# The state-space states of a hybrid encoder's mixer are turned back on VectorE, in place of GpSimd

## The chip, the cores and the metric

The kernel runs on one core of a Trainium2 chip, as one launch. The metric is the device time of that launch in microseconds, the median of several executions; lower is better. The engines of the core are TensorE (PE in the profile), VectorE (DVE), ScalarE (ACT), GpSimd (POOL) and SyncE (SP). They run on their own instruction streams and meet at semaphores.

## The reference, cut to what matters

Two layers over 512 positions of width 1024. Each layer is a half-step SwiGLU network, a mixer of three parallel head groups, and a second SwiGLU network, with a norm before and after each. The change lies in group B of the mixer, a diagonal complex state-space layer (16 groups of 16 channels, 64 complex states each):

```python
m = hybrid_mixer(rms_norm(h, g[2]), ...)        # A: windowed attention, B: s5_mixer, C: forgetting attention
# s5_mixer: h[s] = a * h[s-1] + bu[s], a and h complex, per group and state
_, _, h_re, h_im = lax.associative_scan(_complex_affine_combine, (a_re, a_im, bu_re, bu_im), axis=1)
y = einsum('gcp,bsgp->bsgc', c_re, h_re) - einsum('gcp,bsgp->bsgc', c_im, h_im)
y = gelu(y + d_skip * u);  y = y * sigmoid(y @ glu_w + glu_b)
```

## The kernel before

All matrix products of the networks and projections are done as three float32r products (high by high, high by low, low by high), so TensorE has most of the work. ScalarE rounds each weight tile to its high part, VectorE subtracts to get the low part.

**How the state-space layer is computed.** The 512 positions are 64 chunks of 8. A product with a matrix `vmat` gives each chunk's own contribution to the complex state (`ssm_in`, 128 partitions x 512 columns for the real and as many for the imaginary part: two groups by 64 states on the partitions, 8 such tiles by 64 chunks in the columns). The recurrence over chunks has a complex factor. The kernel takes out its rotation: it multiplies the contributions by a cosine and sine table `rotc` (`ssm_turn`, line 1978: four products and two sums on VectorE, from PSUM into `rot`), so that a scan with the real factor `dec` is left for each part (`ssm_scan`, line 1989: two scans into `gst`). The scanned states are then turned back by the same table, into `hst`: four products of `gst` with `rotc` and two sums. In the kernel before GpSimd does these six operations (lines 2394 to 2399), once `sc_rdy` counts both scans, and then raises `hs_rdy`. Its instruction stream ahead of them issues the DMAs of `cmat` and `tmat`; behind them it waits for the output product's end (`o_mm`, `sy_mm`), sets ones in rows of `kf` and `qf`, and issues the DMAs of the forget rows.

**Who uses the states.** TensorE's `ssm_out` (line 936) waits for `hs_rdy` and multiplies `hst` with `cmat` in 64 small products (line 943), added in PSUM to what `ssm_direct` (line 924) put there. ScalarE's `ssm_evict` takes the sums out of PSUM behind both.

**The order around it** is written out by hand. The attention groups A and C are cut into 24 items (`ITEMS`, the first 8 of group A). TensorE, ScalarE and VectorE each run a loop over steps s, and every step has a fixed list. TensorE (from line 1083): at step 2 `ssm_direct`, at step 3 `ssm_out`, then `scores(s)`, a part of a projection, `attend(s-4)`, `turn(s-3)`, which transposes the probabilities of item s-3, and at step 3 the transposes of the value columns (`values(1)`). ScalarE: at step 3 `ssm_evict`, then `turned(s-3)`, the copy of the transposed probabilities, and `exps(s)`. VectorE (from line 2079): `maxes(s)` (a reduce, line 2002, and a small operation, line 2004), `norms(s-2)` (lines 2016, 2017 and 2019), at step 1 `value_columns` of the projection tile 9 (line 1941), at step 2 the low part of a weight tile (line 1677). `ssm_turn` and `ssm_scan` stand ahead of that loop. `scores(n)` waits until the exponentials of item n-2 are done.

All of this is done once for each of the two layers.

Of the kernel before, what the change touches and what calls it, by code (L numbers as in the profile page):

```python
# [11 lines left out]
ALU = mybir.AluOpType  # L12
# [186 lines left out]
def build(nc, x, norm_gains, ffn1_gate, ffn1_up, ffn1_down, w_in, swa_sinks, lam_re, lam_im, log_dt,  # L199
# [8 lines left out]
    with ExitStack() as ctx:  # L208
        def sb(name, shape, dt=F32):
            return ctx.enter_context(nc.sbuf_tensor(name, shape, dt))  # L210

        def sem(name):
            return ctx.enter_context(nc.semaphore(name))
# [33 lines left out]
        rotc = sb("rotc", [P, 2, ST, NCH])  # L247
# [68 lines left out]
        rot = sb("rot", [P, 4, SEQ])  # L316
        gst = sb("gst", [P, 2, SEQ])
        hst = sb("hst", [P, 2, SEQ])
# [117 lines left out]
        bu_mm = sem("ssm_input_multiplied")  # L436
        rot_rdy = sem("ssm_products_ready")
        sc_rdy = sem("ssm_scanned")
        hs_rdy = sem("ssm_states_ready")
        sy_mm = sem("ssm_output_multiplied")  # L440
        s_mm = sem("scores_ready")
        s_max = sem("score_max_ready")
# [118 lines left out]
        def _(pe):  # L561
# [303 lines left out]
            def mixer(l):  # L865
# [69 lines left out]

                def ssm_out():

                    pe.wait_ge(hs_rdy, l + 1)
                    for t in range(ST):
                        for ri in range(2):  # L940
                            for h in range(2):
                                r = slice(64 * h, 64 * h + 64)
                                mm = pe.matmul(ps[Y_BANK[h]][:, t * NCH + 1:(t + 1) * NCH], cmat[r, ri, t, :],
                                               hst[r, ri, t * NCH:(t + 1) * NCH - 1],
                                               start=False, stop=(ri == 1), skip_group_check=True)
                                if t == ST - 1 and ri == 1:
                                    mm.then_inc(sy_mm if h else o_mm, 1)
# [647 lines left out]
        def _(dve):  # L1595
            V = nc.vector
# [301 lines left out]
            def mixer(l):  # L1898
# [36 lines left out]
                def value_columns(m, v):  # L1935
                    complete(m)
                    if v:

                        dve.wait_ge(vt_mm, l * 3 + v)
                        dve.wait_ge(vs_mm, l + 1)  # L1940
                    V.tensor_tensor(vT[:, :], ps[bank_of(m)[0]][:, :], rstd[:, :], ALU.mult).then_inc(vt_rdy, 1)
                    free(m, vt_rdy, l * 3 + v + 1)
# [46 lines left out]
                def ssm_scan():  # L1989

                    dve.wait_ge(rot_rdy, l * 6 + 6)
                    for ri in range(2):
                        V.tensor_tensor_scan(gst[:, ri, :], dec[:, :, :].rearrange("p t c -> p (t c)"),
                                             rot[:, 2 * ri, :], 0.0, ALU.mult, ALU.add).then_inc(sc_rdy, 1)

                def maxes(n):

                    kind, j, h, i, keys = ITEMS[n]
                    b = n % PROBS
                    dve.wait_ge(s_mm, l * N_ITEMS + n + 1)  # L2000
                    if kind == "swa":
                        mlink(V.tensor_reduce(stat[:, b, 0:4], ps[S_BANK[n % 2]][:, :].rearrange("p (c k) -> p c k", k=P),
                                              AX.X, ALU.max, negate=True))
                        V.tensor_scalar(stat[:, b, 0:4], stat[:, b, 0:4], nsinks[:, l, j:j + 1], None, ALU.min).then_inc(s_max, 1)
                    else:
                        nk = len(keys) * P
                        V.tensor_reduce(stat[:, b, 0:1], ps[S_BANK[n % 2]][:, 0:nk], AX.X, ALU.max,
                                        negate=True).then_inc(s_max, 1)
# [70 lines left out]
                for s_ in range(N_ITEMS + LAG_N):  # L2079
                    if s_ < N_ITEMS:  # L2080
                        maxes(s_)
                    if s_ >= LAG_N:
                        norms(s_ - LAG_N)
                    if s_ in DONE_AT:
                        m = DONE_AT[s_]
                        if COLS[m][0][0] == "v":
                            value_columns(m, 1 + int(COLS[m][0][2]))
                        else:
                            fox_tile(m, [n_ for n_, _ in COLS if n_[:2] in ("kc", "qc")].index(COLS[m][0]))
                    if s_ in LOW_AT:  # L2090
                        u = units_of(LOW_AT[s_])[0]
                        low_unit(base + u, in_slot(u))
                    if s_ in GELU_AT:

                        T = GELU_AT.index(s_)
                        y, (a2, z) = u8[:, 8 * T:8 * T + 8, :].rearrange("p g c -> p (g c)"), gelu_tiles[T]
                        dve.wait_ge(y0_rdy, l * 2 + 2)
                        mlink(V.tensor_tensor(a2, y, y, ALU.mult))
                        mlink(V.tensor_scalar(a2, a2, 0.044715, 1.0, ALU.mult, ALU.add))
                        mlink(V.tensor_tensor(z, a2, y, ALU.mult))  # L2100

                        V.tensor_scalar(z, z, -25.0, None, ALU.max).then_inc(gl_v, 1)
                    if s_ - 2 in GELU_AT:
                        T = GELU_AT.index(s_ - 2)

                        dve.wait_ge(gl_a, l * 12 + 3 * T + 3)
                        y = u8[:, 8 * T:8 * T + 8, :].rearrange("p g c -> p (g c)")
                        V.tensor_tensor(y, y, gelu_tiles[T][1], ALU.mult).then_inc(gl_v, 1)
                    if s_ == GLU_AT + 1:

                        dve.wait_ge(gl_mm, l * 2 + 2)
                        for m in range(2):
                            V.tensor_scalar(gst[:, m, :], ps[GLU_BANK[m]][:, :],
                                            prm[:, bass.ds(R_GLUB + l * 2 + m, 1)], -40.0,
                                            ALU.add, ALU.max).then_inc(gl_lg, 1)
                    if s_ in (GLU_AT + 4, GLU_AT + 5):

                        m = s_ - GLU_AT - 4
                        dve.wait_ge(gl_a, l * 12 + 6 + (4, 6)[m])
                        V.tensor_tensor(yB[:, m, :].rearrange("p (c j) -> p j c", j=CL),  # L2120
                                        us[:, m, :].rearrange("p (j c) -> p j c", j=CL),
                                        gst[:, m, :].rearrange("p (j c) -> p j c", j=CL), ALU.mult).then_inc(gl_v, 1)
                    if s_ in ADD_AT:

                        d = ADD_AT[s_]
                        dve.wait_ge(b_sq, l * KD + d + 1)
                        if d in (1, 5):
                            if d == 5:
                                dve.wait_ge(b_mm, l * 4 + 1)
                            V.tensor_tensor(acc[:, :], sq[:, 0, :], sq[:, 1, :], ALU.add).then_inc(b_add, 1)  # L2130
                        else:
                            dve.wait_ge(b_add, l * 4 + d - 1)
                            V.tensor_tensor(acc[:, :], acc[:, :], sq[:, d % 2, :], ALU.add).then_inc(b_add, 1)
                    if s_ in XLO_AT:
                        x_tile_low(XLO_AT[s_])
                    if s_ in XHI_AT:
                        x_tile(XHI_AT[s_])
                    if s_ - 1 in OUT_SPLIT_AT:
                        i = OUT_SPLIT_AT[s_ - 1]
                        low_unit(l * U_LAYER + U_OUT + i, out_slot(i))  # L2140
# [73 lines left out]
        def _(pool):  # L2214
            G = nc.gpsimd

            def await_(semaphore, value):

                pool.wait_ge(semaphore, value)
                pool.sem_inc(pool_gate, 1)  # L2220
# [12 lines left out]
            def settle(ins):  # L2233

                n[0] += 1
                ins.then_inc(pool_c, 1)
                await_(pool_c, n[0])
# [136 lines left out]
            for l in range(DEPTH):  # L2374
# [13 lines left out]
                pool.dma_start(tmat[:, :, :].rearrange("p g m -> p (g m)"),  # L2388
                               ssm_t[l].rearrange("p g m -> p (g m)")).then_inc(mat_ld2, 16)

                await_(sc_rdy, (l + 1) * 2)
                C, S = (rotc[:, ri, :, :].rearrange("p t c -> p (t c)") for ri in range(2))
                im_s, im_c = rot[:, 1, :], rot[:, 3, :]
                G.tensor_tensor(hst[:, 0, :], gst[:, 0, :], C, ALU.mult)
                G.tensor_tensor(im_s, gst[:, 1, :], S, ALU.mult)
                G.tensor_tensor(hst[:, 1, :], gst[:, 0, :], S, ALU.mult)
                settle(G.tensor_tensor(im_c, gst[:, 1, :], C, ALU.mult))
                G.tensor_tensor(hst[:, 0, :], hst[:, 0, :], im_s, ALU.subtract)
                settle(G.tensor_tensor(hst[:, 1, :], hst[:, 1, :], im_c, ALU.add))
                pool.sem_inc(hs_rdy, 1)  # L2400

                await_(o_mm, l + 1)
                await_(sy_mm, l + 1)
                G.memset(kf[HD:HD + 2, :, :], 1.0)
# [37 lines left out]
DONE_AT = {1: 9, 3: 10, 6: 11, 9: 12, 12: 13, 18: 14}  # L2442
VALUES_AT = (None, 3, 19)

SSM_IN_AHEAD, TURN_AHEAD, SSM_OUT_AT = 7, 10, 3
XHI_AT = {18: 0, 19: 1, 20: 2, 21: 3, 23: 4, 24: 5}
XLO_AT = {19: 0, 20: 1, 21: 2, 22: 3, 24: 4, 25: 5}
# [23 lines left out]
```

## Time and profile before

| what | value |
|---|---|
| median of the executions | 1874.73 us (1874.67 to 1875.17) |
| the profiled execution's own time | 1874.11 us |
| its span, first to last instruction | 1872.3 us |
| TensorE busy | 1856.3 us (99%) |
| TensorE weight loads busy | 1534.4 us (82%) |
| VectorE busy | 986.5 us (53%) |
| ScalarE busy | 710.3 us (38%) |
| GpSimd busy | 202.3 us (11%) |
| TensorE's granted clock | 0.999 of full speed |

The span is shorter than the time because launch and end lie outside of it. A busy share is an average over the whole span; the mixers, the part in question, are the stretches of about 400 to 560 us and 1320 to 1480 us.

### The profile page before, as it was taken

Reading aid. Unit: us, or ns where it says so; the run is one execution under the profiler, and the core shown is the slowest. Engines: PE = TensorE matmul, PEld = TensorE weight load, DVE = VectorE, ACT = ScalarE, POOL = GpSimd, SP = SyncE. Lnnn points to the kernel's source line nnn. Section 1 sums busy time; section 2 is a strip of 40 time slices with the busy share of each in tenths; the row PEclk is TensorE's granted clock in tenths of the full one; section 3 lists DMA queues with packets and bytes.
Section 4 is the critical chain, followed back from the end, with each engine's and each line's share of the span. In section 5 each row is a group of like instructions: output and inputs, shape, how many; then the busy total and the mean of one; then the engine's idle time right before and its main releaser. Section 6 shows DMA issues by size and latency. Waiting matters only on the chain.

```text
span 1872.3 us, 25256 instructions
## 1 busy us (share of the span) xinstructions
PE 1856.3 (99%) x9480; PEld 1534.4 (82%) x9480; DVE 986.5 (53%) x1350; ACT 710.3 (38%) x1115; POOL 202.3 (11%) x420
## 2 busy tenths in 40 slices
PE   9999999999999999999999999999999999999998
PEld 7888888888678888888888888889886888888887
DVE  6664433387757544432476544325877574444323
ACT  5333332255755333322253333223666453333321
POOL 3832000013100000000047200000130000000000
PEclk9999999999999999999999999999999999999999
DMA  6335343343223333343333443333511313333331
GB/s 197 101 103 146 95 119 93 85 144 102 57 68 91 98 93 101 95 121 94 100 93 99 108 132 113 107 95 104 161 51 53 113 57 101 93 98 114 97 93 45
DMA packets 332013, 188.61 MB, mean 101 GB/s; under 512 B 7028, under 2 KB 327512, under 8 KB 330904
## 3 DMA queue, kind: packets, MB, share of 16 engines
q1 hardware_dynamic: 325992, 168.60, 31.3%
q0 software_dynamic: 5824, 18.79, 3.3%
q8 instruction: 57, 0.93, 0.2%
q14 instruction: 28, 0.23, 0.0%
q10 hardware_dynamic: 112, 0.05, 0.0%
HBM read 175.72 MB, written 11.67 MB: 100 GB/s over the span
## 4 chain that ended last, share of the span: by engine, by line
PE 96%; DVE 2%; ACT 2%; issue 0%; DVEq 0%; ACTq 0%
PE ps L595 19%; PE ps L597 18%; PE ps L596 18%; PE ps L804 8%; PE ps L805 8%; PE ps L806 8%; PE ps L652 2%; PE ps L654 2%; PE ps L659 2%; PE ps L990 1%; PE ps L764 1%; PE ps L763 1%; PE ps L765 1%; PE ps L625 1%; PE ps L636 1%; PE ps L627 1%
## 5 line engine op out<-in xcount | busy, mean ns | idle before, releaser
L1677 DVE TENSOR_TENSOR wl<-raw,wh 128x1024 fp32r<-128x1024 f32 (+1 forms) x260 | 344.4, 1325 | 729.3 <-ACT wh L1175 728.0
L595 PE MATMUL ps<-xh,wh 128*128 128x512 f32 x1536 | 606.1, 395 | 2.2 <-ACT vc L1398 2.2
L597 PE MATMUL ps<-xh,wl 128*128 128x512 f32 x1536 | 598.2, 389 | 0.0
L596 PE MATMUL ps<-xl,wh 128*128 128x512 f32 x1536 | 597.9, 389 | 0.0
L1175 ACT ACTIVATE wh<-raw 128x1024 fp32r<-128x1024 f32 (+1 forms) x260 | 295.8, 1139 | 621.4 <-PE ps L806 324.6
L595 PEld LDWEIGHTS ps<-xh,wh 128*128 128x128 f32 x1536 | 288.4, 188 | 66.1 <-issue 4.8
L597 PEld LDWEIGHTS ps<-xh,wl 128*128 128x128 f32 x1536 | 288.3, 188 | 60.5
L596 PEld LDWEIGHTS ps<-xl,wh 128*128 128x128 f32 x1536 | 288.5, 188 | 60.0 <-issue 1.9
L804 PE MATMUL ps<-Hh,wh 128*128 128x512 f32 x638 | 248.4, 389 | 0.0
L806 PE MATMUL ps<-Hh,wl 128*128 128x512 f32 x638 | 248.2, 389 | 0.0
L805 PE MATMUL ps<-Hl,wh 128*128 128x512 f32 x638 | 248.2, 389 | 0.0
L806 PEld LDWEIGHTS ps<-Hh,wl 128*128 128x128 f32 x638 | 119.7, 188 | 25.0
L804 PEld LDWEIGHTS ps<-Hh,wh 128*128 128x128 f32 x638 | 119.8, 188 | 24.8
L805 PEld LDWEIGHTS ps<-Hl,wh 128*128 128x128 f32 x638 | 119.8, 188 | 24.7
L1312 ACT ACTIVATE Hh<-full 128x512 fp32r<-128x512 f32 (+1 forms) x88 | 55.6, 632 | 164.5 <-DVE full L1787 164.5
L1308 ACT ACTIVATE sig<-sig 128x512 f32<-128x512 f32 x88 | 55.7, 633 | 142.2 <-DVE sig L1777 142.2
L1780 DVE TENSOR_TENSOR sig<-sig,rstd 128x512 f32<-128x512 f32 x88 | 61.6, 700 | 11.9 <-ACT sig L1308 4.7
L1794 DVE TENSOR_TENSOR Hl<-full,Hh 128x512 fp32r<-128x512 f32 (+1 forms) x88 | 60.0, 682 | 2.8 <-ACT Hh L1312 2.8
L1777 DVE TENSOR_TENSOR sig<-ps,rstd 128x512 f32<-128x512 f32 x88 | 60.2, 684 | 1.9 <-DVE full L1787 0.9
L1787 DVE TENSOR_TENSOR full<-ps,sig 128x512 f32<-128x512 f32 x88 | 60.1, 683 | 1.8 <-PE ps L597 1.4
L2377 POOL DMA_DIRECT2D vmat<-ssm_v x2 | 1.1, 542 | 502.8 <-PE ps L669 502.8
L2293 POOL MEMSET dskT<- 32x16 f32 x2 | 0.2, 106 | 460.7 <-PE ps L765 449.6
(390 smaller groups left out, 2020.0 us busy)
## 6 DMA issues: line engine op xcount, KB each, us to landing
raw<-in_ffn_gate SPq DMA_DIRECT2D x88, 512.0 KB, 3.8
raw<-in_ffn_up SPq DMA_DIRECT2D x88, 512.0 KB, 3.8
raw<-in_ffn_down SPq DMA_DIRECT2D x64, 704.0 KB, 4.5
raw<-in_w_in SPq DMA_DIRECT2D x28, 512.0 KB, 4.1
raw<-in_w_out SPq DMA_DIRECT2D x16, 512.0 KB, 3.6
xrow<-in_x SPq DMA_DIRECT2D x4, 512.0 KB, 7.2
ssm_t<-evict POOLq DMA_DIRECT2D x8, 256.0 KB, 3.6
ssm_v<-evict POOLq DMA_DIRECT2D x8, 256.0 KB, 3.5
```

The lines of the kernel that those rows point to most:

```text
L595: pe.matmul(bank, w_tile(True, slot, kw), xh[:, kx, :], start=first, stop=False)
L596: pe.matmul(bank, w_tile(True, slot, kw), xl[:, kx, :], start=False, stop=False)
L597: return pe.matmul(bank, w_tile(False, slot, kw), xh[:, kx, :], start=False, stop=last)
L804: pe.matmul(bank, wh[:, slot, k, :], Hh[:, f, :], start=(f == 0), stop=False)
L805: pe.matmul(bank, wh[:, slot, k, :], Hl[:, f, :], start=False, stop=False)
L806: mm = pe.matmul(bank, wl[:, slot, k, :], Hh[:, f, :], start=False, stop=(f == KF - 1))
L1175: act.activation(w_high(slot, k0, nk), raw[:, slot4, 0:nk - k0, :], ACT.Copy).then_inc(w_hi, 1)
L1677: V.tensor_tensor(w_low(slot, k0, nk), raw[:, slot4, 0:nk - k0, :], w_high(slot, k0, nk).bitcast(F32), ALU.subtract).then_inc(w_split, 1)
L1777: V.tensor_tensor(sig[:, 0, :], ps[2 * b][:, :], rstd[:, :], ALU.mult).then_inc(si_v, 1)
L1780: V.tensor_tensor(sig[:, 1, :], sig[:, 1, :], rstd[:, :], ALU.mult).then_inc(si_v, 1)
L1787: V.tensor_tensor(full[:, fb, :], ps[2 * b + 1][:, :], sig[:, 1, :], ALU.mult).then_inc(h_full, 1)
L1794: V.tensor_tensor(Hl[:, f_slice, :], full[:, b:b + 1, :], Hh[:, f_slice, :].bitcast(F32), ALU.subtract).then_inc(h_lo, 1)
```

## The change

The six operations leave GpSimd's stream. VectorE gets them as `ssm_states()`, placed at step 1 (`STATES_AT`) of its loop over the items, behind `maxes(1)` and ahead of the value columns. The inputs, the outputs, the intermediate tiles (`rot[:, 1]`, `rot[:, 3]`), shapes and types are the same. The four products count up `sc_rdy`, and VectorE waits for all four ahead of the two sums. The semaphore for TensorE is now raised by each of the two sums, so `ssm_out` waits for two counts in each layer. GpSimd's stream goes from the DMA issues of `cmat` and `tmat` straight to its wait for the output product.

```diff
@@ TensorE, ssm_out
-                    pe.wait_ge(hs_rdy, l + 1)
+                    pe.wait_ge(st_rdy, (l + 1) * 2)
@@ VectorE, mixer
+                def ssm_states():
+
+                    dve.wait_ge(sc_rdy, l * 6 + 2)
+                    C, S = (rotc[:, ri, :, :].rearrange("p t c -> p (t c)") for ri in range(2))
+                    for dst, ri, c in ((hst[:, 0, :], 0, C), (rot[:, 1, :], 1, S), (hst[:, 1, :], 0, S), (rot[:, 3, :], 1, C)):
+                        V.tensor_tensor(dst, gst[:, ri, :], c, ALU.mult).then_inc(sc_rdy, 1)
+                    dve.wait_ge(sc_rdy, l * 6 + 6)
+                    V.tensor_tensor(hst[:, 0, :], hst[:, 0, :], rot[:, 1, :], ALU.subtract).then_inc(st_rdy, 1)
+                    V.tensor_tensor(hst[:, 1, :], hst[:, 1, :], rot[:, 3, :], ALU.add).then_inc(st_rdy, 1)
@@ VectorE, the loop over the items
                 for s_ in range(N_ITEMS + LAG_N):
                     if s_ < N_ITEMS:
                         maxes(s_)
+                    if s_ == STATES_AT:
+                        ssm_states()
                     if s_ >= LAG_N:
                         norms(s_ - LAG_N)
@@ GpSimd
-                await_(sc_rdy, (l + 1) * 2)
-                C, S = (rotc[:, ri, :, :].rearrange("p t c -> p (t c)") for ri in range(2))
-                im_s, im_c = rot[:, 1, :], rot[:, 3, :]
-                G.tensor_tensor(hst[:, 0, :], gst[:, 0, :], C, ALU.mult)
-                G.tensor_tensor(im_s, gst[:, 1, :], S, ALU.mult)
-                G.tensor_tensor(hst[:, 1, :], gst[:, 0, :], S, ALU.mult)
-                settle(G.tensor_tensor(im_c, gst[:, 1, :], C, ALU.mult))
-                G.tensor_tensor(hst[:, 0, :], hst[:, 0, :], im_s, ALU.subtract)
-                settle(G.tensor_tensor(hst[:, 1, :], hst[:, 1, :], im_c, ALU.add))
-                pool.sem_inc(hs_rdy, 1)
-
                 await_(o_mm, l + 1)
@@ constants
+STATES_AT = 1
```

## Rows read from the trace of the kernel before

**Rows 1.** The page: busy time, share and instructions of each engine.
```profile
PE 1856.3 (99%) x9480; PEld 1534.4 (82%) x9480; DVE 986.5 (53%) x1350; ACT 710.3 (38%) x1115; POOL 202.3 (11%) x420
```
**Rows 2.** Waits of TensorE, whole span, two longest: us in total, times, longest.
```profile
PE ps L595 <- ACT vc L1398: 2.2, 2, 1.1
PE ps L1022 <- ACT probT L1449: 2.0, 6, 0.6
```
**Rows 3.** Timeline of TensorE, both mixers: start, us, engine, line, operation [idle before].
```profile
433.32 0.50 PE L595 MATMUL ps<-xh,wh 128*128 128x512 f32 x1
...
439.00 1.09 PE L966 MATMUL ps<-kz,qa 64*64 64x128 f32 x16
...
440.56 3.79 PE L933 MATMUL ps<-u,tmat 128*128 128x64 f32 x32
444.43 0.23 PE L961 MATMUL ps<-maskb,identb 128*128 128x128 bf16 x1
...
445.61 0.50 PE L595 MATMUL ps<-xh,wh 128*128 128x512 f32 x1
...
451.29 3.79 PE L943 MATMUL ps<-hst,cmat 64*128 64x63 f32 x64
...
456.03 0.66 PE L990 MATMUL ps<-ident,prob 128*128 128x128 f32 x4
...
1375.02 3.79 PE L943 MATMUL ps<-hst,cmat 64*128 64x63 f32 x64
```
**Rows 4.** Timeline of GpSimd, both mixers.
```profile
441.36 1.26 POOL L2394 TENSOR_TENSOR hst<-gst,rotc 128x512 f32<-128x512 f32 x1 [20.24 <-DVE gst L1993]
...
447.75 1.29 POOL L2399 TENSOR_TENSOR hst<-hst,rot 128x512 f32<-128x512 f32 x1
455.33 1.80 POOL L2404 MEMSET kf<- 2x2048 f32 x1 [6.29 <-PE ps L943]
...
1371.48 1.29 POOL L2399 TENSOR_TENSOR hst<-hst,rot 128x512 f32<-128x512 f32 x1
```
**Rows 5.** Timeline of VectorE, first mixer, at `ssm_turn`.
```profile
431.71 2.47 DVE L1983 TENSOR_TENSOR rot<-ps,rotc 128x512 f32<-128x512 f32 x4
434.33 0.69 DVE L1986 TENSOR_TENSOR rot<-rot 128x512 f32<-128x512 f32 x1
...
435.54 1.22 DVE L1677 TENSOR_TENSOR wl<-raw,wh 128x1024 fp32r<-128x1024 f32 x1
```
**Rows 6.** Timeline of VectorE, first mixer, from the scans to step 3.
```profile
441.09 0.67 DVE L2002 TENSOR_REDUCE stat<-ps 128x4 f32<-128x512 f32 x1
...
443.80 0.68 DVE L1941 TENSOR_TENSOR vT<-ps,rstd 128x512 f32<-128x512 f32 x1
445.72 0.69 DVE L2002 TENSOR_REDUCE stat<-ps 128x4 f32<-128x512 f32 x1 [1.25 <-PE ps L966]
446.45 1.36 DVE L2004 TENSOR_SCALAR stat<-stat,nsinks 128x4 f32<-128x4 f32 x1
447.73 0.15 DVE L2016 TENSOR_TENSOR stat<-stat 128x4 f32<-128x4 f32 x1
...
448.13 1.47 DVE L2019 TENSOR_TENSOR prob<-prob,stat 128x512 f32<-128x512 f32 x1
449.51 1.21 DVE L1677 TENSOR_TENSOR wl<-raw,wh 128x1024 fp32r<-128x1024 f32 x1
456.15 0.69 DVE L2002 TENSOR_REDUCE stat<-ps 128x4 f32<-128x512 f32 x1 [5.42 <-PE ps L966]
...
457.01 0.16 DVE L2016 TENSOR_TENSOR stat<-stat 128x4 f32<-128x4 f32 x1
...
458.03 1.40 DVE L1953 SCALAR_TENSOR_TENSOR qf<-ps,rstd 64x512 f32<-64x512 f32 x2
```
**Rows 7.** Timeline of ScalarE, first mixer, exponentials of item 0 and `ssm_evict`.
```profile
444.07 0.30 ACT L1435 ACTIVATE stat<-stat,sinks 128x4 f32<-128x4 f32 x1
...
455.21 1.09 ACT L1510 ACTIVATE u<-ps 128x512 f32<-128x512 f32 x2 [5.67 <-PE ps L943]
```

More of the change, by code:

```diff
@@ L438, in build @@
         sc_rdy = sem("ssm_scanned")
-        hs_rdy = sem("ssm_states_ready")
+        st_rdy = sem("ssm_states_ready")
         sy_mm = sem("ssm_output_multiplied")
```

## The prediction

> **What bounds the kernel now.** I read the busy shares first. TensorE is busy for 1856.3 of 1872.3 us [rows 1], so the reader should ask of every other engine only one thing: does TensorE wait for it? The view of waits answers that. Its longest entries for TensorE are 2.2 us for copied value columns and 2.0 us in six pieces for copied probabilities, both on ScalarE [rows 2]; no entry names the state-space states, VectorE's items or GpSimd. The third view is the timeline of TensorE in the mixer, beside those of GpSimd, VectorE and ScalarE in the same microseconds [rows 3, 4, 6, 7]. There the reader sees that the states are ready at 449.04 (the last of the six GpSimd operations starts at 447.75 and takes 1.29) and that TensorE comes to them only at 451.29. So they are 2.25 us early. In the second mixer it is the same: 1371.48 + 1.29 = 1372.77 against 1375.02, again 2.25 us [rows 3, 4].
>
> **Part 1, what goes.** Six GpSimd operations of 1.26 to 1.29 us, from 441.36 to 449.04, 7.7 us in each mixer [rows 4]. Nobody waits at their end, so their removal by itself is worth nothing. GpSimd reaches its next wait earlier, but that wait ends with TensorE's 64 output products, 6.29 us after the six operations [rows 4]. It waits for the same event in the new kernel, and the memsets and the DMA issues of the forget rows behind it start when they start now. No DMA is moved past anything: those of the two matrices are issued ahead of the removed operations, those of the forget rows behind a wait that ends last in both kernels.
>
> **Part 2, what VectorE gets.** The trace has the same pattern with the same count, shape and type, four products, a wait for all of them, two sums [rows 5]. From the first product to the first sum it takes 434.33 - 431.71 = 2.62 us, and from there to the next operation 435.54 - 434.33 = 1.21 us: 3.83 us in all. The products there read one operand in PSUM, those of the change read both in SBUF; a sum with both in SBUF takes 0.69 us, and the four take 2.47 us at a spacing near 0.6, so I take the same price.
>
> The bound from above is the dearest row of a VectorE product of this size: 1.47 us, with the next operation 449.51 - 448.13 = 1.38 us later [rows 6]. Six of them are 8.3 us. That row ran beside GpSimd's operations, the row at ssm_turn did not, and in the new kernel GpSimd has nothing to do there. So the nearest row is the one at ssm_turn. The bound from below is the same 3.83 us: no row of this size is shorter.
>
> **Part 3, what VectorE gets back.** Beside GpSimd its small operations are stretched. Two maxes take 443.80 - 441.09 = 2.71 us; the undisturbed one at 456.15 takes 0.86 us to the next operation, so two are 1.72, and 1.0 us comes back. The third's small operation takes 1.28 us to the next (446.45 to 447.73) where the undisturbed reduce and small operation together take 0.86 and the reduce is 0.7 of it: 1.1 us back. The product of the first norms takes 1.47 against 0.69 us: 0.8 us back [rows 5, 6]. That is 2.9 of the 3.83 us, and VectorE's idle 1.25 us ahead of the third maxes takes in the rest.
>
> The Trainium skill, "SBUF — State Buffer", section "Who interferes with whom", puts it as a rule: an operation of the Vector engine with two inputs in SBUF contends with a GpSimd operation that reads SBUF, and one of them waits until the other is through. The stretched rows agree (0.8 us on a product, 1.1 us on a small operation), and by the rule the new place has no opponent. The skill's "VectorE: DVE Perf Modes", section "The DRAIN you can't avoid", says that a semaphore between chained operations costs nothing extra. At ssm_turn the wait ahead of the sums leaves 434.33 - (431.71 + 2.47) = 0.15 us idle, so the row decides; by the page the states would be ready 0.15 us sooner, on a path that nobody waits for.
>
> **The new timeline, first mixer.** VectorE starts the first maxes at 441.09 as now, since all ahead of it is untouched. Two maxes: 442.81. Products and sums: first sum at 445.43, next operation free at 446.64, and the second sum's end, where TensorE is released, at about 446.7. TensorE needs it at 451.29, so the states are 4.6 us early in place of 2.25. Behind them: value columns until 447.3 (now 444.5; TensorE turns them behind 456.03, 9 us of cover), third maxes until 448.2, the first norms with 458.03 - 457.01 = 1.02 us until 449.2 (TensorE turns those probabilities at 456.03), the low part of a weight tile until 450.4, against 450.72 now [rows 3, 6]. Then VectorE waits for TensorE's next scores; that wait is 5.42 us long today and ends by TensorE. ScalarE likewise waits 5.67 us for the output products [rows 7]. So by 456 us all four engines stand where they stand now, and nothing is carried on. This cover would be gone if VectorE were 4.6 us late at the states or 5 us late at the low part.
>
> **Is there a gain on TensorE?** One small one. The scores of item 2 start at 444.43; the 32 products ahead end at 440.56 + 3.79 = 444.35, and the exponentials of item 0 end at 444.07 + 0.30 = 444.37 [rows 3, 7]. With the first maxes about 0.5 us sooner (half of the 1.0 above) the exponentials no longer hold TensorE: at most 0.08 us in each mixer. Against a gain of TensorE through less traffic in SBUF: 24 projection products take 439.00 - 433.32 = 5.68 us with GpSimd idle and 451.29 - 445.61 = 5.68 us with its operations beside them [rows 3]. The bounds of this part are 0 and -0.16 us; I take -0.1.
>
> **The sum** is made against the profiled execution's own time, 1874.11 us (a span of 1872.3 and 1.8 around it): 1874.11 - 0.1 = 1874.0. The median of the runs shown stands 0.62 us above it, so I forecast 1874.6 us for the median.
>
> **Rivals.** A difference under 0.2%, 3.7 us, is what I count as no change.
> (a) VectorE's products run at the dear rate after all, and the states come late. The place is TensorE's wait ahead of the 64 output products, the point from which it decides 451.29. With maxes at their present 2.71 us and six operations of 1.38: 443.80 + 8.3 = 452.1, and some 0.1 for the last to be done, 452.2: 0.9 us late, 1.8 us for two mixers, so 1876.5 us. For it speaks that VectorE has paid these prices in this very stretch; against it that every stretched row starts while GpSimd computes. It would need 1.9 us late in each mixer, some 0.24 us more on each of the six, to be slower by over 0.2%. Chance 3%.
> (b) The order on VectorE delays ScalarE, and through it TensorE. The third maxes ends 0.4 us later (448.2 against about 447.8), so the exponentials of item 2 end near 450. TensorE needs them for the scores of item 4, behind 456. If some wait there that the view lumps together were tight, the price is these 0.4 us twice: 1875.4 us. Against it: TensorE's and ScalarE's 5 us of slack at 450 to 455. Chance 5%.
> (c) Faster by more than a trace. VectorE is what the chain goes through ahead of 442, and a lighter VectorE could bring everything forward. It would need all of the 2.9 us that comes back to reach TensorE in both mixers, 5.8 us, so 1868.9 us. Against it: they come back behind 441, where TensorE has no wait but 0.08 us, and the six operations use them up. Chance 2%.
> (d) The change doesn't take the work from where it matters, since nothing there matters: this is my forecast, 90%.
>
> **How the numbers follow.** The forecast's own scatter is the median's, which among the runs shown is 0.5 us wide, and some tenths for what moves unseen in other waits. Its own range is 1873.9 to 1875.4. For 8 in 10 I also take in (b) and part of (a): 1873.7 to 1875.9. Faster by over 0.2% (under 1871.0): 2%. Slower by over 0.2% (over 1878.5): 2%, the part of (a) and (b) with prices beyond those worked out. Same: 96%.
>
> **What would show it.** Right: in the new trace VectorE has four products from about 442.8, the sums end near 446.7, TensorE's 64 output products start at 451.2 to 451.3 with no wait for VectorE ahead of them, the maxes' small operations are back under 0.3 us, and GpSimd is busy for some 15 us less (twice 7.7). Wrong in part 2: products longer than 0.7 us or a first sum later than 445.5. Wrong in part 3: stretched small operations although GpSimd is idle. The whole is wrong if a wait of TensorE for the states appears, if the output products start later than 451.5, or if TensorE's waits behind 456 us (the entries on copied probabilities and value columns) are not the same to within some tenths.

## The result, and the profile after

The changed kernel takes 1879.48 us (median of 10 executions, 1878.53 to 1881.64) against 1874.78 us for the kernel before (also ten executions): a ratio of 1.0024, with a 95% interval of 1.0016 to 1.0033. The forecast was 1874.6 us with a range up to 1875.9 us. It is 4.7 us slower, by more than the 3.7 us that the prediction counted as no change.

The profiled execution took 1879.35 us, its span is 1877.5 us, 5.2 us longer than the one before. What is late is plain from the waits of TensorE, the view of [rows 2] (columns: engine, tile and line, what it waited for: us in total, times, longest):

```profile
PE ps L595 <- DVEq L1912: 3.8, 2, 1.9
PE ps L595 <- ACT vc L1398: 2.2, 2, 1.1
PE ps L1022 <- ACT probT L1449: 2.0, 6, 0.6
```

The lower two are those of [rows 2]. The first is new: a projection product waits twice for 1.9 us on VectorE's queue at line 1912. That line is `dve.sem_inc(proj_free[...], 1)` in the helper `free`: VectorE tells TensorE that a PSUM bank of the projections may be written again. At this place `free` is called by the value columns of step 1 (line 1942). They read projection tile 9 out of PSUM bank 1, and tile 10, which TensorE starts at step 2 (`PART_AT` has `2: (10, 0, 2)`), uses the same bank (`IN_BANK1`). So the value columns don't only feed the transposes of step 3. They also free a bank that TensorE wants right behind the scores of item 2.

VectorE's timeline in the changed kernel, which answers to [rows 6] (start, length, engine and line, operation, and in brackets the idle time before it):

```profile
442.73 0.23 DVE L2014 TENSOR_SCALAR stat<-stat,nsinks 128x4 f32<-128x4 f32 x1
442.86 0.69 DVE L2001 TENSOR_TENSOR hst<-gst,rotc 128x512 f32<-128x512 f32 x1
...
444.67 0.68 DVE L2001 TENSOR_TENSOR rot<-gst,rotc 128x512 f32<-128x512 f32 x1
445.39 0.69 DVE L2003 TENSOR_TENSOR hst<-hst,rot 128x512 f32<-128x512 f32 x1
446.00 0.69 DVE L2004 TENSOR_TENSOR hst<-hst,rot 128x512 f32<-128x512 f32 x1
446.60 0.69 DVE L1941 TENSOR_TENSOR vT<-ps,rstd 128x512 f32<-128x512 f32 x1
...
448.16 0.23 DVE L2014 TENSOR_SCALAR stat<-stat,nsinks 128x4 f32<-128x4 f32 x1
...
448.70 0.69 DVE L2029 TENSOR_TENSOR prob<-prob,stat 128x512 f32<-128x512 f32 x1
```

And TensorE's, which answers to [rows 3]:

```profile
440.65 3.79 PE L933 MATMUL ps<-u,tmat 128*128 128x64 f32 x32
444.28 0.22 PE L961 MATMUL ps<-maskb,identb 128*128 128x128 bf16 x1
444.43 1.09 PE L966 MATMUL ps<-kz,qa 64*64 64x128 f32 x16
447.40 0.50 PE L595 MATMUL ps<-xh,wh 128*128 128x512 f32 x1 [1.88 <-DVEq L1912]
...
448.43 0.59 PE L596 MATMUL ps<-xl,wh 128*128 128x512 f32 x1
448.82 0.63 PE L597 MATMUL ps<-xh,wl 128*128 128x512 f32 x1
449.25 0.63 PE L595 MATMUL ps<-xh,wh 128*128 128x512 f32 x1
...
451.81 0.43 PE L595 MATMUL ps<-xh,wh 128*128 128x512 f32 x1
...
454.66 3.79 PE L943 MATMUL ps<-hst,cmat 64*128 64x63 f32 x64
```

The reader sees three things. The states run as forecast: first product at 442.86, first sum at 445.39, last sum started at 446.00 and TensorE doesn't need them before 454.66. The value columns start at 446.60, where they started at 443.80 before [rows 6], and the projection products start 0.11 us after the columns end at 447.29. And the products from 448.8 to 451.8 stand 0.43 us apart, where they stand 0.23 us apart elsewhere: TensorE's clock has fallen. The view of stretches says so too (columns: stretch, its length, TensorE busy, granted clock as a share of full, DMA share, GB/s):

```profile
440.00:448.00 8.00, 6.12 (x58) 1.00 0.02 5
448.40:451.80 3.40, 3.40 (x9) 0.51 0.00 0
451.80:455.00 3.20, 3.20 (x19) 0.99 0.55 164
```

0.51 is, to the edges of the stretch, the lower of TensorE's two levels, 1.2 GHz. It costs 1.6 us: the 24 products take 454.66 - 447.40 = 7.26 us, where they took 451.29 - 445.61 = 5.68 us before [rows 3]. In the second mixer of this execution the clock stayed at full speed behind the same wait, there 1.87 us.

One thing got faster. From the first of the 32 direct products to the scores of item 2 it is 444.28 - 440.65 = 3.63 us, and 444.43 - 440.56 = 3.87 before [rows 3]: 0.24 us in this mixer, and 0.21 in the other (3.62 against 3.83). The balance of the spans is then 3.75 (two waits) + 1.6 (one fall of the clock) - 0.5 = 4.9 of 5.2 us.

### The profile page after: what moved, and what is told of

The parts are those of the page before. It is cut to its first block, busy times and chain, and to the rows that moved or that the text cites. A ratio compares the mean times of both kernels' runs of the same rounds, so it can differ in the third digit from the quotient of the medians.

```text
span 1877.5 us, 25248 instructions
## 1 busy us (share of the span) xinstructions
PE 1857.8 (99%) x9480; PEld 1535.3 (82%) x9480; DVE 989.1 (53%) x1362; ACT 710.3 (38%) x1115; POOL 189.0 (10%) x408
## 4 chain that ended last, share of the span: by engine, by line
PE 93%; DVE 4%; ACT 2%; issue 1%; DVEq 0%; ACTq 0%
PE ps L595 18%; PE ps L597 18%; PE ps L596 18%; PE ps L805 8%; PE ps L806 8%; PE ps L804 8%; PE ps L652 2%; PE ps L654 2%; PE ps L659 2%; PE ps L990 1%; PE ps L764 1%; PE ps L763 1%; PE ps L765 1%; PE ps L625 1%; PE ps L636 1%; PE ps L627 1%
```

## The experiments

Theory BANK: the delay is the late release of the bank, and its size is the time by which the value columns come behind TensorE's need (about 445.5 us in the first mixer). Theory LOAD: VectorE has 3.8 us more to do in each mixer, and that delays TensorE wherever it stands. A second question is what the rest above 3.75 us is, and why the executions of the changed kernel spread over 3 us.

**e1, the states behind the value columns.**

```diff
                 for s_ in range(N_ITEMS + LAG_N):
                     if s_ < N_ITEMS:
                         maxes(s_)
-                    if s_ == STATES_AT:
-                        ssm_states()
                     if s_ >= LAG_N:
                         norms(s_ - LAG_N)
                     if s_ in DONE_AT:
                         ...                      # value_columns at step 1
+                    if s_ == STATES_AT:
+                        ssm_states()
```

> The six operations stay on VectorE but stand behind the value columns of step 1, not ahead of them. Theory BANK (TensorE waits at the projection part of step 2 for the PSUM bank that the value columns free): the columns start near 442.9 us as VectorE is free, the bank is free near 443.7, 1.8 us before TensorE wants it; the states end near 447.7, 3.5 us before TensorE wants them at 451.2; the wait of 1.9 us at L595 is gone in both mixers, and the time is 1874.7 us (1874.3 to 1875.2), that of the kernel before. Theory LOAD (3.8 us more work on VectorE delays TensorE wherever it stands): 1878.5 to 1879.5 us as in the changed kernel.

Measured: 1874.93 us (1873.99 to 1878.11) against 1875.02 us for the kernel before on that chip, ratio 0.9999 (0.9990 to 1.0008). A second measurement of the same kernel, e10, stands below. VectorE's timeline of e1 (this execution runs about 1 us behind the one of before by then, TensorE's scores of item 2 too):

```profile
443.93 0.68 DVE L1941 TENSOR_TENSOR vT<-ps,rstd 128x512 f32<-128x512 f32 x1
444.76 0.69 DVE L2001 TENSOR_TENSOR hst<-gst,rotc 128x512 f32<-128x512 f32 x1
...
447.90 0.68 DVE L2004 TENSOR_TENSOR hst<-hst,rot 128x512 f32<-128x512 f32 x1
...
450.37 1.22 DVE L1677 TENSOR_TENSOR wl<-raw,wh 128x1024 fp32r<-128x1024 f32 x1
457.01 0.69 DVE L2012 TENSOR_REDUCE stat<-ps 128x4 f32<-128x512 f32 x1 [5.42 <-PE ps L966]
```

The work on VectorE is that of the changed kernel, the wait at line 1912 is not in the trace, and the idle 5.42 us of VectorE at the step's end are exactly those of [rows 6]. LOAD is out: the same 3.8 us cost nothing one place later in the list.

**e2, products ahead, sums behind.**

```diff
-                    if s_ == STATES_AT:
-                        ssm_states()
+                    if s_ == STATES_AT:
+                        ssm_state_products()     # the four products
...
                     # behind value_columns at step 1
+                    if s_ == STATES_AT:
+                        ssm_state_sums()         # the wait and the two sums
```

> The four products stand ahead of the value columns, the two sums behind them. BANK: the columns start at 442.86 + 2.41 = 445.3 and free the bank near 446.05; TensorE wants it near 445.5, so it waits 0.5 to 0.6 us in each mixer: 1874.7 + 1.1 = 1875.8 us (1875.5 to 1876.2), and no fall of the granted clock behind so short a wait. LOAD: unchanged, 1878.5 to 1879.5 us.

Measured: 1876.11 us (1875.31 to 1878.13), ratio 1.0007 (0.9998 to 1.0016). The waits of TensorE in its trace have one entry for VectorE's queue again:

```profile
PE ps L595 <- DVEq L1912: 1.1, 2, 0.6
```

Two waits of 0.56 us, as worked out, and 1.1 us in the median. Whether the clock falls behind so short a wait stays open. The profiled execution shows no fall. Four of the eleven executions lie at 1877.3 to 1878.1, some 2 us above most others, three of them with a mean granted clock of 0.998 where the rest have 0.999 or 1.000. So the clock probably fell in these, but no trace shows behind which wait: e1 has such executions too, and its trace shows two falls, both behind a wait that the kernel before has as well (last section).

**e3, the states behind the third maxes.** Only `STATES_AT = 2`.

> The six operations stand at step 2, behind the third maxes. BANK: the bank is free near 443.7; the third maxes wait for TensorE's scores (445.6) and end near 446.5, the states end near 450.4, 0.8 us before TensorE wants them, the first norms near 451.4 and the low part near 452.6, both before TensorE wants them: no wait, 1874.7 us (1874.3 to 1875.2). LOAD, or a state path that is tighter than worked out: slower than 1876 us.

Measured: 1874.98 us (1874.60 to 1877.59), ratio 1.0000 (0.9991 to 1.0009). The last sum ends at 450.96 and the output products start at 451.82 in its trace; no wait for either. Counted from the scores of item 2 (444.98 here, 444.28 in the changed kernel), the last sum starts 5.3 us behind them in place of 1.7. So the states may come at least 3.6 us later than in the changed kernel and still cost nothing.

**e4, the states left on GpSimd, the value columns late.**

```diff
# the kernel before
                     if s_ < N_ITEMS:
                         maxes(s_)
+                    if s_ == 2:
+                        value_columns(TILE["vc0"], 1)
...
-                    if s_ in DONE_AT:
+                    if s_ in DONE_AT and s_ != 1:
```

> The kernel before, with the states on GpSimd; only the value columns are moved, from step 1 to behind the third maxes at step 2. BANK: the third maxes end near 447.7, as in the trace of before, the columns end near 448.4, the bank is free near 448.5 and TensorE, which wants it near 445.5, waits 3.0 us in each mixer: 1874.8 + 6.0 = 1880.8 us, and up to 3 us more where the granted clock falls behind the wait. A theory by which the move off GpSimd as such makes the kernel slower expects 1874.8 us.

Measured: 1883.85 us (1883.41 to 1884.34), ratio 1.0046 (1.0033 to 1.0060).

```profile
PE ps L595 <- DVEq L1912: 5.6, 2, 2.8
```

The expectation had 3.0 us for each wait. This is TensorE's timeline in e4 behind the first:

```profile
449.50 0.50 PE L595 MATMUL ps<-xh,wh 128*128 128x512 f32 x1 [2.79 <-DVEq L1912]
449.84 0.39 PE L596 MATMUL ps<-xl,wh 128*128 128x512 f32 x1
450.07 0.45 PE L597 MATMUL ps<-xh,wl 128*128 128x512 f32 x1
450.32 0.63 PE L595 MATMUL ps<-xh,wh 128*128 128x512 f32 x1
```

Here nothing of the change is left but the late columns, and the wait of the changed kernel is there, larger. 5.6 us of the 8.8 us are the two waits. Behind each the products stand 0.43 us apart for some 3 us in the trace, at the lower clock, and the 24 products take 7.26 and 7.27 us in place of 5.68; this makes up the rest, 2 x 1.6 us. All five executions lie within 1 us, at a mean granted clock of 0.997 or 0.998, so it very likely happened in all of them.

**e5, the changed kernel once more,** for comparison on one chip with e6 to e8.

> The changed kernel itself, once more, beside the next three on one chip. Both theories: a wait of 1.9 us at L595 in each mixer, 3.75 us, and behind some of these waits a stretch of about 3.4 us at the lower granted clock that costs 1.6 us. So single executions of 1878.5, 1880.1 or 1881.7 us, with the median near 1879.5 us.

Measured: 1879.63 us (1878.41 to 1881.61), ratio 1.0027 (1.0017 to 1.0038), with the same two waits of 1.9 us. The median is as expected, the steps are not: the profiled execution has one fall of the clock and takes 1879.27 us, where the expectation had 1880.1. It had left out what TensorE gains at the scores of item 2, 0.24 us in one mixer and 0.21 in the other.

**e6, TensorE kept busy while it waits.**

```diff
# the changed kernel, TensorE
+                    if s == 2:
+                        spin(6, 10)       # ten bf16 products of 384 columns, result not used
                     if s in PART_AT:
                         project_part(*PART_AT[s])
```

> The changed kernel, with ten bf16 products of 384 columns into a bank that nobody uses then, put on TensorE at step 2 ahead of the projection part, where it otherwise waits; their result is not used. Theory BANK with the clock as a second term (the granted clock falls because TensorE stood idle): the 1.9 us are spent on these products in place of idling, the bank comes free at the same time, so 3.75 us of delay stay, but the granted clock does not fall: 1878.5 us (1878.2 to 1878.9), and the spread over the executions is under 1 us. Rival (the falls have nothing to do with this wait, or the rest above 3.75 us is another delay): median near 1879.5 us with the same spread as the changed kernel.

Measured: 1878.50 us (1877.88 to 1879.39), ratio 1.0019 (1.0010 to 1.0028).

```profile
446.05 1.09 PE L966 MATMUL ps<-kz,qa 64*64 64x128 f32 x16
447.07 1.80 PE L674 MATMUL ps<-maskb,identb 128*128 128x384 bf16 x10
449.02 0.50 PE L595 MATMUL ps<-xh,wh 128*128 128x512 f32 x1
449.36 0.40 PE L596 MATMUL ps<-xl,wh 128*128 128x512 f32 x1
449.59 0.39 PE L597 MATMUL ps<-xh,wl 128*128 128x512 f32 x1
```

The projection starts as late as in the changed kernel (2.97 us after the scores begin, in both), so the bank's delay is kept. But the products behind it run at full speed, in both mixers of the trace, the executions spread over 1.5 us in place of 3.2 (under 1 us was expected), and the highest of eleven is lower than six of the eight of e5. The useless products make the median 1.1 us lower than that of e5 on the same chip. The two waits, 3.75 us, less the 0.5 us that TensorE gains at the scores, are 3.3 us, and e6 lies 3.5 us above the kernel before; what the changed kernel has on top is the fall of the clock behind an idle TensorE. The spread that is left is not: the execution in the trace is the slowest of the eleven, 1879.39 us, and its mixers show no fall.

**e7, the states at the end of step 2.** `STATES_AT = 2`, and the call stands behind the low part of the weight tile.

> The six operations stand at the very end of step 2, behind the first norms and the low part of the weight tile. BANK (there is a second, separate deadline: the states themselves, where TensorE reaches its output products): the bank is free in time; third maxes until 446.5, norms until 447.5, low part until 448.65, states ready near 452.5 where TensorE wants them at 451.2: the wait is 1.3 us at L943 in each mixer, 1874.9 + 2.6 = 1877.5 us, and up to 1.6 us more for each wait behind which the granted clock falls. If only the bank counted: 1874.9 us.

Measured: 1877.66 us (1877.02 to 1883.70), ratio 1.0018 (1.0009 to 1.0027).

```profile
452.38 0.69 DVE L2004 TENSOR_TENSOR hst<-hst,rot 128x512 f32<-128x512 f32 x1
...
453.12 1.11 PE L943 MATMUL ps<-hst,cmat 64*128 64x63 f32 x16 [1.26 <-DVE hst L2004]
```

Here the states are late, 1.26 us in each mixer. This is the other deadline, the one that the prediction looked at, and it lies where it was put. Seven executions lie at 1877.0 to 1878.0, the four others 2 to 6 us higher at a mean granted clock of 0.995 to 0.997. The slowest, 1883.70 us, is more than the two falls of 1.6 us that the expectation allowed for; no trace shows what happened in it.

**e8, the copy of the last values sooner.** The traces of before and of e1 share a wait of 1.1 us for the last value columns (L1398). e8 is e1 with this edit on ScalarE:

```diff
                         turned(s - LAG_T)
+                    if s == 19:
+                        values(VALUES_AT.index(s))
                     if s < N_ITEMS:
                         exps(s)
...
-                    if s in VALUES_AT:
+                    if s in VALUES_AT and s != 19:
```

> The kernel of e1 (states behind the value columns) with one more edit on ScalarE: at step 19 the copy of the last value columns stands ahead of the exponentials and the pair's output, not behind them. TensorE waits 1.08 us for this copy in each mixer (L595 behind L1398), also in the kernel before. The copy comes about 0.9 us sooner (0.5 of exponentials, 0.5 of the pair's output). Expected: 1.6 to 1.9 us less than e1, near 1873.1 us, and less spread, since TensorE no longer stands idle there. Rival (the exponentials and the pair's output that are pushed back make TensorE wait instead): 1874.5 us or more.

Measured: 1874.47 us (1874.13 to 1874.70), ratio 0.9995 (0.9986 to 1.0004). The expected 1.6 to 1.9 us did not come:

```profile
PE ps L595 <- DVE wl L1679: 2.0, 2, 1.0
```

TensorE waits 1.02 us ahead of the output projection in place of 1.08, held now by the low part of a weight tile. The copy was only the last of two things that come within 0.1 us of each other. The smaller spread did come, 0.6 us over eleven executions, but not for the reason given, since TensorE stands idle nearly as long; why is not shown.

**e9, that low part sooner as well.**

```diff
# e8, VectorE
+                    if s_ == 19:
+                        low_unit(l * U_LAYER + U_OUT + 1, out_slot(1))
                     if s_ in XHI_AT:
                         x_tile(XHI_AT[s_])
-                    if s_ - 1 in OUT_SPLIT_AT:
+                    if s_ - 1 in OUT_SPLIT_AT and s_ != 19:
```

> The kernel of e8 with one more edit: at step 19 VectorE computes the low part of the output projection's second weight tile ahead of the branch tile (0.75 us), not behind it. In e8 the wait of TensorE for the copied values gave way to one of 1.0 us for this low part. Expected: the low part starts when ScalarE's high part is done, 0.4 to 0.5 us sooner, and the wait shrinks to 0.5 to 0.6 us in each mixer: 0.9 us less than e8, near 1873.6 us. Rival (the branch tile that is pushed back, or the values' copy, holds TensorE instead): 1874.5 us, as e8.

Measured: 1874.04 us (1873.30 to 1874.36, eleven executions) against 1875.21 us for the kernel before (1874.32 to 1876.71), ratio 0.9992 (0.9983 to 1.0001). The wait for the low part is 0.7 us, where 0.5 to 0.6 was expected:

```profile
PE ps L595 <- DVE wl L1679: 1.4, 2, 0.7
```

**e10, e1 once more, beside e9.**

> The kernel of e1 once more, beside e9 on the same chip: 1874.9 us, no wait for the bank. It is what the gain of e8 and e9 over the plain move is read against; if e9's edits do nothing, the two are equal.

Measured: 1874.49 us (1873.82 to 1877.57), ratio 0.9995 (0.9986 to 1.0005). The two edits of e9 are worth 0.45 us against this, by the medians; the waits, 1.09 and 0.70 us, would give 0.8. In its trace, as in that of e1, TensorE comes from the direct products to the scores of item 2 in 3.63 us. It is 3.62 or 3.63 us in every trace with the states on VectorE, and 3.83 to 3.87 in those with the states on GpSimd, before and e4.

## Why the prediction was wrong

What bounds the kernel was read rightly: TensorE, with hardly a wait. So was part 1: GpSimd's operations go, and its next wait ends with TensorE's output products in both kernels; its idle time ahead of the memset is 36.95 us in place of 6.29 [rows 4], with the same releaser:

```profile
458.70 1.80 POOL L2405 MEMSET kf<- 2x2048 f32 x1 [36.95 <-PE ps L943]
```

Part 2 is right to 0.1 us: first sum at 445.39 (forecast 445.43), and 3.74 us from the first product to the value columns (forecast 3.83). Part 3 too: the small operation of the maxes takes 0.23 us where the third took 1.36 [rows 6], and the product of the norms 0.69 us where it took 1.47. Rival (a), states that come late, did not happen; e7 shows its price where it is forced. (One sum in it is off: to get from 0.9 to 1.9 us late, six operations would each have to take some 0.17 us more, not 0.24.)

The step that failed is in "The new timeline": "value columns until 447.3 (now 444.5; TensorE turns them behind 456.03, 9 us of cover)". The time of the columns is right, 447.29. Their cover is not. The step named one user of `value_columns`, the transposes, and left out the other. The function ends in `free(m, ...)`, which releases PSUM bank 1 to the projection tile 10, and TensorE comes to that tile at 445.61 [rows 3]. The cover was 445.61 - 444.48 = 1.1 us, the shift was 2.8 us, and the difference of 1.7 us, with 0.1 for the release itself and 0.1 by which TensorE is there sooner, is the wait of 1.88 us. Both numbers stood in the rows. The view of waits could not warn, since a wait that has cover has no entry, and the sentence of the prediction that no entry names VectorE's items was taken as if it said how much cover there is. All the forecast's later points rest on this one.

The rivals missed it in the same way. (b) was nearest, "The order on VectorE delays ScalarE, and through it TensorE", at a price of 0.8 us; the delay came without ScalarE, through the bank. The list of what would prove the forecast wrong named a wait for the states, not one for what stands behind them. One of its signs did come, output products later than 451.5 (454.66), but it says nothing of the cause.

Two sizes were off besides. The gain at the scores of item 2 is 0.24 us in the first mixer and 0.21 in the second, not 0.08 at most: the pipelined end of the 32 products, 440.56 + 3.79, is later than the moment from which the next could start, so it is no bound on when TensorE was held. And no term was kept for the clock, so that even 3.75 us of waits would have been read as 1878.4 us; the measured 1879.5 us has 1.1 us more in the median. The traces of the changed kernel and e6 show that this is the fall of the clock behind the wait, 1.6 us for each, less the 0.5 us gained at the scores.

The two places on the Trainium skill do not bear on the miss. With GpSimd idle, the product of the norms takes 0.69 us in the new trace, against 1.47 us beside GpSimd [rows 6]. That agrees with the rule of the Trainium skill, "SBUF — State Buffer" ("Who interferes with whom"), that an operation of the Vector engine with two inputs in SBUF contends with a GpSimd operation that reads SBUF. The small operation of the maxes, which has one tensor input, got shorter as well, from 1.36 to 0.23 us; that GpSimd's operations had stretched it is read from these rows. As to the semaphore, the first sum starts 0.72 us after the last product in the new trace, where products without a wait start 0.60 us apart. So 0.1 us is paid here, on a path with 8 us of slack in this trace. The Trainium skill, "VectorE: DVE Perf Modes" ("The DRAIN you can't avoid"), has a semaphore between chained operations at no extra cost, from a measurement of copies; for these operations the trace decides.

What stays open is whether the states on VectorE, well placed, are any faster than on GpSimd. e1, e3 and e10 have ratios of 0.9999, 1.0000 and 0.9995, with 1.0 well inside each interval. The gain of 0.2 us a mixer is visible in all the traces, and can't be told in the times. e9 is the fastest kernel of the study, 1.2 us below the one before, and its slowest execution (1874.36 us) is level with the fastest of before on that chip (1874.32 us); its interval still reaches 1.0001, so it is likely, not settled, that it beats the kernel before. Part of the 1.2 us is that 8 of the 21 executions of before lie at 1876.1 us or more, all but one at a mean granted clock of 0.998; none of e9 does.

## What to carry to other kernels

When work is put ahead of an operation, list everything that this operation releases, its result, its semaphores and the buffers or banks that it frees, and work out the cover of each one; the one with the least cover counts, and here it was the bank. A wait that is covered is not in the view of waits, so its cover has to be read from the timelines, as the distance between the release and the instruction that needs it. And where a wait is removed, look for what lands next to it: in e8 the second thing was 0.1 us behind the first.

## What the runs showed of the hardware

TensorE's granted clock fell from 2.4 to 1.2 GHz for about 3.3 us behind waits of 1.1 to 2.8 us, and that costs 1.6 us on top of the wait. It did not fall each time. In the profiled executions of the changed kernel (its own and e5) it fell behind one of the two waits of 1.9 us, in e4 behind both of 2.8 us. The waits of 1.1 us for the value columns, which the kernel before has too, had no fall behind them in its trace nor in that of e10, and one behind each in that of e1. This is the first of the two:

```profile
514.92 0.47 PE L595 MATMUL ps<-xh,wh 128*128 128x512 f32 x1 [1.09 <-ACT vc L1398]
515.23 0.57 PE L596 MATMUL ps<-xl,wh 128*128 128x512 f32 x1
515.60 0.63 PE L597 MATMUL ps<-xh,wl 128*128 128x512 f32 x1
```

In the kernel before, the same products stand 0.23 us apart. e1's profiled execution is its slowest, 1878.11 us, 3.2 us above its median, and its two falls account for that. So the falls explain much of the spread of single executions here, and they are why products whose result nobody uses made e6 faster than the changed kernel. They don't explain all of it, as e6's own spread of 1.5 us shows.
